# Odd mixer of a two-block transformer on one core: the mean squares of a head group are taken one unit ahead of the product with their root

## The chip, the cores and the metric

The kernel runs on one core of a Trainium2 chip. The metric is the device time of one execution in microseconds (us), the median of several runs. TensorE is called PE here (its weight load PEld), VectorE DVE, ScalarE ACT, GpSimd POOL and SyncE SP, as in the profile.

## What is computed

Two blocks of two layers each act on x (512 tokens by 1024). The layers are an even mixer, memory cross attention and a feed-forward network, an odd mixer with the same two behind it, and then the four parts of the second block. The change lies in the odd mixer of the first block, which is differential attention with a norm per head:

```python
def diff_attention(q, k, v, lam):          # per block of 128 queries
    s = jnp.einsum('bqhcd,bkhcd->bhcqk', qi, k).astype(jnp.float32) * scale
    p = jax.nn.softmax(s, axis=-1)
    a = p[:, :, 0] - lam * p[:, :, 1]
    return jnp.einsum('bhqk,bkhe->bqhe', a.astype(v.dtype), v)

def odd_mixer(x, w_in, lam_p, subln_g, w_out, lam_init):
    q, k, v = jnp.split(x @ w_in, 3, axis=-1)
    q, k = rope(q), rope(k)                # 8 heads x 2 parts of 64
    ...
    o = diff_attention(q, k, v, lam)       # 8 heads of 128
    o = rms_norm(o, subln_g) * (1.0 - lam_init)
    return o.reshape(B_, S, C_WIDTH) @ w_out
```

rms_norm divides each head's 128 values by the root of their mean square plus a small constant.

## The kernel before

The program is a chain of ten stages. Inside a stage each engine runs its own in-order list of instructions, and semaphores tie the lists together. Projections take fp32 weights as a sum of two rounded parts (`whi`, `wlo`), which POOL or ACT make from panels that SP loads; PE then does three products for each (L480 to L482). Before a stage's attention, and after it, `phase_end` makes PE, ACT and DVE wait for one another (L454).

The attention of the odd mixer is cut into 32 units u, one for each pair of query block and head (u // 8 is the block, u % 8 the head). Four units make a group g, so there are 8 groups, and the output of a group is one PSUM bank (banks 6 and 7 in turn). The loops of the three engines go over a step i, and each handles different units in it:

- PE (`pe_units`): scores of unit i (L1582, two parts, into PSUM banks 0 and 1 or 2 and 3, free once the exponentials of unit i - 2 are done), four transposes of the weights of unit i - 3 (L820), then the four products with v for unit i - 4 (L834).
- ACT (`act_units`): the copy of unit i - 3's transposed weights to SBUF (L847), for one unit in four the squares of a whole group into `d_sq` (L1489), then the two exponentials of unit i (L1477).
- DVE (`dve_units`): `stat(i)` takes the maxima of unit i (L1543) and then does `combine(i - 1)`: a reciprocal (L1531), a small product for the ratio (L1532) and the difference of the two softmaxes into `d_a` (L1537).

At the step 6 units behind the last unit of a group, which is i = 9, 13, 17, 21, 25 and 29 for groups 0 to 5, DVE also calls `store(g)` behind `stat`. It sums the squares (L1554), forms the squared row sum times the constant (L1555), adds the two up (L1557) and so releases POOL, which raises four numbers per partition to the power -0.5 (L1571). DVE waits for that, and multiplies the group's PSUM bank by the result into `d_row` (L1560). Groups 6 and 7 are stored when the 32 units are through. POOL prepares no weights between the first and the last of its eight roots: they stand in its list ahead of the next panel.

The next use of a group's bank is the product with v of the first unit two groups on, at PE's step i = 4g + 12; it waits for `o_out`. After the last store, `phase_end` releases the transposes of `d_row` (L567).

Of the kernel before, what the change touches and what calls it, by code (L numbers as in the profile page):

```python
# [53 lines left out]
def build(nc, a, out, stages):  # L54
    with ExitStack() as ctx:
        sems = {}

        def sem(name):
            sems[name] = ctx.enter_context(nc.semaphore(name))
            return sems[name]  # L60
# [60 lines left out]
        def pcol(name, i=0, n=None):  # L121
            o, w = PAR[name]
            return par[:, o + i:o + (w if n is None else i + n)]
# [180 lines left out]
        pv_done = sem("pv_done")  # L304
# [146 lines left out]
        def phase_end(eng, me):  # L451

            n_phase[me][0] += 1
            eng.drain().then_inc(phase[me], 1)  # L454
            for other in ("pe", "act", "dve"):
                if other != me:
                    eng.wait_ge(phase[other], n_phase[me][0])
# [121 lines left out]
        def dve_turn(dve, dst_hi, dst_lo, k0, blocks, bank, t, gain=None):  # L579
            n_turn["dve"] += 1  # L580
            dve.wait_ge(turned, n_turn["dve"])
            dve.wait_ge(hi_ready, n_turn["dve"])
            for b in range(0, blocks, 4):
                lo, hi = (dst[:, k0 + b:k0 + b + 4, 128 * t:128 * t + 128] for dst in (dst_lo, dst_hi))
                src = PS[:, bank + b // 4, :].rearrange("p (k c) -> p k c", k=4)
                if gain is None:
                    m = dve.tensor_tensor(lo, src, hi.bitcast(F32), ALU.subtract)
                else:
                    m = dve.scalar_tensor_tensor(out=lo, in0=src, scalar=gain, in1=hi.bitcast(F32),
                                                 op0=ALU.mult, op1=ALU.subtract)  # L590
            m.then_inc(lo_ready, 1)
# [175 lines left out]
        def evacuations(eng, me, jobs, f, after=lambda j: None):  # L767

            done = {"act": evac_act, "dve": evac_dve}[me]
            for j in jobs:  # L770
                if j.eng == me:
                    eng.wait_ge(proj_ready, j.ready)
                    f(j).then_inc(done, 1)
                    after(j)


        class Units:
# [4 lines left out]
            behind = 4  # L782
# [66 lines left out]
                if i < A.n:  # L849
                    exps(i)  # L850

        def dve_units(dve, A, stats_, store):

            todo = []
            behind = A.behind
            for i in range(A.n + behind + 1):
                if i < A.n:
                    stats_(i)
                    if A.last_of(i):
                        todo.append((i, A.group(i)))  # L860
                while todo and (todo[0][0] + behind <= i or i >= A.n):
                    u, g = todo.pop(0)
                    dve.wait_ge(pv_done, A.u0 + u + 1)
                    store(g, A.ob(u)).then_inc(o_out, 1)
# [168 lines left out]
        def stage_even(st, jobs):  # L1033
# [151 lines left out]
            def dve(dve, step):  # L1185
# [156 lines left out]
                def store(g, bank):  # L1342
# [4 lines left out]
                                             PS[:, bank, :].rearrange("p (h d) -> p h d", h=8),  # L1347
                                             rec[:, 8 * g:8 * g + 8].unsqueeze(2).to_broadcast([P, 8, 64]), ALU.mult)
                dve_units(dve, A, stat, store)
                phase_end(dve, "dve")  # L1350
                dve_rows(dve, 0, KD)
# [79 lines left out]
        def stage_odd(st, jobs):  # L1431
            A = Units(8 * NT, lambda u: 4, [0, 2], [4, 5], [6, 7], lambda u: u // 4, exp_done,
                      lambda u: d_a[:, u % 3, :], lambda u: d_pt[:, u % 2, :], lambda u: u % 4 == 3)
            A.behind = 6
            chunk = lambda c: slice(128 * c, 128 * c + 128)
            swapped, swap_read = S_("rope_swapped"), S_("rope_swap_read")
            rope_jobs = [j for j in jobs if j.name in "qk"]
# [3 lines left out]
            rms_cols = lambda g: [rec[:, o:o + 4] for o in (8 * (g % 2), 8 * (g % 2) + 4)]  # L1441
# [55 lines left out]
            def dve(dve, step):  # L1497

                lv = pcol("lam").rearrange("p (a b d) -> p a b d", a=2, b=2)
                step(dve.tensor_tensor(lam_tmp, lv[:, :, 0, :], lv[:, :, 1, :], ALU.mult))  # L1500
                dve.tensor_reduce(scol[:, 16:18], lam_tmp, AX_X, ALU.add).then_inc(lam_in, 1)
                dve.wait_ge(lam_exp, 1)
                step(dve.tensor_tensor(scol[:, 20:21], scol[:, 19:20], scol[:, 18:19], ALU.subtract))
                step(dve.tensor_scalar(scol[:, 21:22], scol[:, 20:21], -LAM_INIT, None, ALU.add))
                step(dve.tensor_scalar(gain, pcol("subln_g"), 1.0 - LAM_INIT, None, ALU.mult))
                dve.memset(rec[:, 16:20], -0.5)
                dve.wait_ge(*loads["rope"])

                def evac(j):
                    for c in range(2):  # L1510
                        n = j.i + c + (8 if j.name == "k" else 0)
                        dst = (d_qT if j.name == "q" else d_kT)[:, j.i + c, :]
                        dve.wait_ge(swapped, n + 1)
                        step(dve.scalar_tensor_tensor(out=dst, in0=PS[:, 2 * j.slot[0] + c, :],
                                                      scalar=0.125 if j.name == "q" else 1.0,
                                                      in1=d_cs[:, 0, :], op0=ALU.mult, op1=ALU.mult))
                        dve.tensor_tensor(d_tmp[:, 0, :], d_sw[:, n % 2, :], d_cs[:, 1, :], ALU.mult).then_inc(swap_read, 1)
                        dve.wait_ge(swap_read, n + 1)
                        m = dve.tensor_tensor(dst, dst, d_tmp[:, 0, :], ALU.add)
                        if c == 0:  # L1520
                            step(m)

                    return m
                evacuations(dve, "dve", jobs, evac)
                phase_end(dve, "dve")

                def combine(u):
                    dve.wait_ge(exp_done, A.u0 + u + 1)

                    ratio = scol[:, 24 + u % 2:25 + u % 2]  # L1530
                    step(dve.reciprocal(ratio, rsum[:, 2 * u + 1:2 * u + 2]))  # L1531
                    step(dve.scalar_tensor_tensor(out=ratio, in0=ratio, scalar=scol[:, 21:22],  # L1532
                                                  in1=rsum[:, 2 * u:2 * u + 1], op0=ALU.mult, op1=ALU.mult))
                    if u >= 3:

                        dve.wait_ge(pt_psum, A.u0 + u - 2)
                    dve.scalar_tensor_tensor(out=d_a[:, u % 3, :], in0=d_p[:, u % 3, 1, :], scalar=ratio,  # L1537
                                             in1=d_p[:, u % 3, 0, :], op0=ALU.mult, op1=ALU.add).then_inc(p_ready, 1)

                def stat(u):  # L1540
                    dve.wait_ge(s_ready, A.u0 + u + 1)
                    n = 2 * (u % 32)
                    dve.tensor_reduce(nmx[:, n:n + 2], PS[:, 2 * (u % 2):2 * (u % 2) + 2, :], AX_X, ALU.max, negate=True)\  # L1543
                        .then_inc(stat_ready, 1)
                    if u >= 1:
                        combine(u - 1)
                    if u == A.n - 1:
                        combine(u)

                def store(g, bank):  # L1550
                    s0, ms, rstd_ = rsum[:, 8 * g:8 * g + 8:2], *rms_cols(g)
                    heads = lambda ap: ap.rearrange("p (h d) -> p h d", h=4)
                    dve.wait_ge(sq_done, g + 1)
                    dve.tensor_reduce(ms, heads(d_sq[:, g % 2, :]), AX_X, ALU.add).then_inc(sq_in, 1)  # L1554
                    step(dve.scalar_tensor_tensor(out=rstd_, in0=s0, scalar=EPS, in1=s0, op0=ALU.mult, op1=ALU.mult))  # L1555
                    dve.wait_ge(sq_in, g + 1)
                    dve.scalar_tensor_tensor(out=ms, in0=ms, scalar=1.0 / 128, in1=rstd_, op0=ALU.mult, op1=ALU.add)\  # L1557
                        .then_inc(rms_in, 1)
                    dve.wait_ge(rms_root, g + 1)
                    return dve.tensor_tensor(heads(d_row[:, g // 2, 512 * (g % 2):512 * (g % 2) + 512]), heads(PS[:, bank, :]),  # L1560
                                             rstd_.unsqueeze(2).to_broadcast([P, 4, 128]), ALU.mult)
                dve_units(dve, A, stat, store)
                phase_end(dve, "dve")
                for t in range(NT):
                    dve_turn(dve, xT_hi, xT_lo, 0, KD, 2 * t, t, gain)
# [848 lines left out]
```

## Time and profile before

| quantity | value |
|---|---|
| median of 3 runs | 3089.56 us (3088.67 to 3089.89) |
| the profiled execution, its own time | 3092.29 us |
| its span | 3090.5 us |
| busy shares of the span | PE 95%, PEld 80%, DVE 29%, ACT 24%, POOL 55% |
| mean granted clock of PE | 0.977 of full speed |
| the odd mixer's attention | from about 1052 to 1154 us of the span |

The busy shares are means over ten stages with different limits. The 100 us of the attention have to be read by themselves.

### The profile page before, as it was taken

The numbers are of one execution on the slowest core, as the hardware profiler recorded it, in microseconds if no ns is written. First come the engines' busy times: TensorE is split into PE (matmuls) and PEld (weight loads), VectorE is DVE, ScalarE is ACT, GpSimd is POOL, SyncE is SP. The second block draws the span as 40 slices with busy tenths as digits, with TensorE's granted clock in tenths as the row PEclk, the third lists the DMA queues.
The fourth block names the chain that finished last, engine by engine and source line by source line (L and its number), as shares of the span: only waits on it lengthen the run. The fifth ranks groups of instructions, "written<-read, shape, count | busy, mean of one in ns | idle before, by whom it ended". The sixth has DMA issues, their size and how long they took to land.

```text
span 3090.5 us, 35458 instructions
## 1 busy us (share of the span) xinstructions
PE 2951.2 (95%) x14760; PEld 2460.0 (80%) x14760; DVE 907.9 (29%) x1436; ACT 727.0 (24%) x1438; POOL 1706.4 (55%) x1433
## 2 busy tenths in 40 slices
PE   8988999999999989999999999899999998999998
PEld 7776878888888658788888887788888886788887
DVE  3745303211025473032110221732110237521102
ACT  2225313101024363231010221442100133321001
POOL 5830471666656514716666566536666565466663
PEclk9998999999999999999999999999999998899999
DMA  4321331333223202413222333003222231032222
GB/s 146 113 102 35 99 135 39 112 101 101 96 82 116 69 15 100 132 42 109 96 96 96 95 104 96 1 15 123 95 96 96 96 103 55 20 118 96 96 96 82
DMA packets 184548, 271.20 MB, mean 88 GB/s; under 512 B 6708, under 2 KB 145972, under 8 KB 184388
## 3 DMA queue, kind: packets, MB, share of 16 engines
q1 hardware_dynamic: 174240, 243.28, 24.0%
q10 hardware_dynamic: 10148, 25.66, 2.4%
q8 instruction: 116, 1.90, 0.3%
q14 instruction: 44, 0.36, 0.0%
HBM read 266.79 MB, written 2.13 MB: 87 GB/s over the span
## 4 chain that ended last, share of the span: by engine, by line
PE 79%; DVE 8%; POOL 5%; ACT 3%; DMA 3%; issue 1%; ACTq 0%; DVEq 0%; POOLq 0%
PE PS L480 23%; PE PS L482 23%; PE PS L481 23%; POOL wlo L2230 4%; PE PS L834 3%; PE PS L567 2%; PE PS L820 1%; DVE a_qk L1223 1%; DVE nmx L1543 1%; PE PS L975 1%; PE PS L1420 1%; ACT whi L606 1%; PE PS L1916 0%; DMA raw<-mem_wkv 0%; DVE d_a L1537 0%
## 5 line engine op out<-in xcount | busy, mean ns | idle before, releaser
L2230 POOL TENSOR_TENSOR wlo<-raw,whi 128x512 fp32r<-128x512 f32 x920 | 1194.9, 1331 | 509.6 <-ACT whi L606 509.6
L480 PE MATMUL PS<-xT_hi,whi 128*128 128x512 f32 (+1 forms) x2304 | 850.1, 369 | 20.5 <-POOL wlo L2230 20.2
L482 PE MATMUL PS<-xT_hi,wlo 128*128 128x512 f32 (+1 forms) x2304 | 846.3, 367 | 0.0
L481 PE MATMUL PS<-xT_lo,whi 128*128 128x512 f32 (+1 forms) x2304 | 845.9, 367 | 0.0
L2223 POOL TENSOR_SCALAR whi<-raw 128x1024 fp32r<-128x1024 f32 x388 | 414.9, 1088 | 691.4 <-DMA raw<-ffn_w 227.2
L480 PEld LDWEIGHTS PS<-xT_hi,whi 128*128 128x128 f32 x2304 | 438.3, 190 | 95.3 <-POOL wlo L2230 13.3
L481 PEld LDWEIGHTS PS<-xT_lo,whi 128*128 128x128 f32 x2304 | 438.6, 190 | 70.7 <-issue 1.0
L482 PEld LDWEIGHTS PS<-xT_hi,wlo 128*128 128x128 f32 x2304 | 438.5, 190 | 70.2
L1018 DVE TENSOR_TENSOR htmp<-sil,PS 128x512 f32<-128x512 f32 x88 | 56.5, 683 | 804.4 <-ACT sil L1003 804.4
L480 PE MATMUL PS<-whi,h_hi 128*128 128x512 f32 x704 | 274.9, 391 | 1.9 <-POOL wlo L2230 1.9
L482 PE MATMUL PS<-whi,h_lo 128*128 128x512 f32 x704 | 274.0, 389 | 0.0
L481 PE MATMUL PS<-wlo,h_hi 128*128 128x512 f32 x704 | 273.9, 389 | 0.0
L480 PE MATMUL PS<-whi,xT_hi 128*128 128x512 f32 x672 | 265.8, 396 | 5.5 <-DVE s_kT L2084 2.7
L482 PE MATMUL PS<-whi,xT_lo 128*128 128x512 f32 x672 | 262.8, 391 | 0.0
L481 PE MATMUL PS<-wlo,xT_hi 128*128 128x512 f32 x672 | 262.8, 391 | 0.0
L1003 ACT ACTIVATE sil<-PS 128x512 f32<-128x512 f32 x88 | 47.9, 597 | 812.8 <-PE PS L482 812.8
L708 DVE SCALAR_TENSOR_TENSOR x_row<-x_row,PS 128x1024 f32<-128x1024 f32 x40 | 48.8, 1221 | 562.5 <-PE PS L482 561.8
L606 ACT ACTIVATE whi<-raw 128x1024 fp32r<-128x1024 f32 x72 | 72.1, 1051 | 477.6 <-DMA raw<-ffn_w 179.0
L480 PEld LDWEIGHTS PS<-whi,h_hi 128*128 128x128 f32 x704 | 132.1, 188 | 30.7 <-POOL wlo L2230 3.6
L480 PEld LDWEIGHTS PS<-whi,xT_hi 128*128 128x128 f32 x672 | 127.0, 189 | 34.9 <-POOL wlo L2230 4.8
L482 PEld LDWEIGHTS PS<-whi,h_lo 128*128 128x128 f32 x704 | 132.1, 188 | 27.6
L481 PEld LDWEIGHTS PS<-wlo,h_hi 128*128 128x128 f32 x704 | 132.2, 188 | 27.2
(355 smaller groups left out, 3154.2 us busy)
## 6 DMA issues: line engine op xcount, KB each, us to landing
raw<-ffn_w SPq DMA_DIRECT2D x66, 1024.0 KB, 5.1
raw<-ffn_w_gu SPq DMA_DIRECT2D x44, 1024.0 KB, 5.0
raw<-ffn_w_down SPq DMA_DIRECT2D x22, 1024.0 KB, 5.0
raw<-mem_wkv SPq DMA_DIRECT2D x16, 1024.0 KB, 5.3
raw<-even_w_in SPq DMA_DIRECT2D x14, 1024.0 KB, 5.2
raw<-ev_w_in SPq DMA_DIRECT2D x14, 1024.0 KB, 5.3
raw<-odd_w_in SPq DMA_DIRECT2D x12, 1024.0 KB, 5.1
raw<-od_w_in SPq DMA_DIRECT2D x10, 1024.0 KB, 5.1
```

Of the source, the lines that this page charges most:

```text
L480: pe.matmul(o, lhs[0], rhs[0], start=start, stop=False, skip_group_check=True)
L481: pe.matmul(o, lhs[0], rhs[1], start=False, stop=False, skip_group_check=True)
L482: return pe.matmul(o, lhs[1], rhs[0], start=False, stop=stop, skip_group_check=True)
L567: m = pe.transpose(PS[:, bank + b // 4, 128 * (b % 4):128 * (b % 4) + 128], src[:, 128 * b:128 * b + 128], ident)
L606: act.activation(whi[b][:, cs], raw[b][:, cs], ACT.Copy).then_inc(panel_hi_act, 1)
L708: step(dve.scalar_tensor_tensor(out=xt, in0=xt, scalar=ALPHA, in1=two_banks(t), op0=ALU.mult, op1=ALU.add, accum_out=zsum[:, t:t + 1]))
L820: m = pe.transpose(PS[:, A.ptb(u), 128 * k:128 * k + 128], A.p(u)[:, 128 * k:128 * k + 128], ident)
L834: m = pe.matmul(PS[:, A.ob(u), c0:c0 + dv], A.pt(u)[:, 128 * k:128 * k + 128], v, start=k == 0, stop=k == A.nk(u) - 1, skip_group_check=True)
L1003: act.activation(sil[:, i % 2, :], PS[:, 2 * j.slot[0] + c, :], ACT.Silu).then_inc(sil_ready, 1)
L1018: m = dve.tensor_tensor(htmp[:, i % 2, :], sil[:, i % 2, :], PS[:, 2 * j.slot[1] + c, :], ALU.mult)
L2223: pool.tensor_scalar(whi[b][:, cs], raw[b][:, cs], 1.0, 1.0, ALU.mult, ALU.mult).then_inc(panel_hi, 1)
L2230: m = pool.tensor_tensor(wlo[b][:, cs], raw[b][:, cs], whi[b][:, cs].bitcast(F32), ALU.subtract)
```

## The change

`dve_units` gets a further function, `prepare`, which it calls at the step where `store` was called before; `store` is called one step later, since `A.behind` goes from 6 to 7. In the odd mixer the work of `store` up to L1557 becomes `mean_squares`, passed as `prepare`; what is left in `store` is the wait for POOL's root and the product. After the last unit, the two remaining groups are both prepared before the first of them is stored. The other stages pass no `prepare` and keep their order.

```diff
--- before.py
+++ after.py
@@ -849,15 +849,21 @@
                 if i < A.n:
                     exps(i)
 
-        def dve_units(dve, A, stats_, store):
-
-            todo = []
+        def dve_units(dve, A, stats_, store, prepare=None):
+
+            todo, to_prepare = [], []
             behind = A.behind
             for i in range(A.n + behind + 1):
                 if i < A.n:
                     stats_(i)
                     if A.last_of(i):
                         todo.append((i, A.group(i)))
+                        to_prepare.append((i, A.group(i)))
+
+                while prepare and to_prepare and (to_prepare[0][0] + behind - 1 <= i or i >= A.n):
+                    u, g = to_prepare.pop(0)
+                    dve.wait_ge(pv_done, A.u0 + u + 1)
+                    prepare(g)
                 while todo and (todo[0][0] + behind <= i or i >= A.n):
                     u, g = todo.pop(0)
                     dve.wait_ge(pv_done, A.u0 + u + 1)
@@ -1431,7 +1437,7 @@
         def stage_odd(st, jobs):
             A = Units(8 * NT, lambda u: 4, [0, 2], [4, 5], [6, 7], lambda u: u // 4, exp_done,
                       lambda u: d_a[:, u % 3, :], lambda u: d_pt[:, u % 2, :], lambda u: u % 4 == 3)
-            A.behind = 6
+            A.behind = 7
             chunk = lambda c: slice(128 * c, 128 * c + 128)
             swapped, swap_read = S_("rope_swapped"), S_("rope_swap_read")
             rope_jobs = [j for j in jobs if j.name in "qk"]
@@ -1547,19 +1553,23 @@
                     if u == A.n - 1:
                         combine(u)
 
-                def store(g, bank):
+                heads = lambda ap: ap.rearrange("p (h d) -> p h d", h=4)
+
+                def mean_squares(g):
                     s0, ms, rstd_ = rsum[:, 8 * g:8 * g + 8:2], *rms_cols(g)
-                    heads = lambda ap: ap.rearrange("p (h d) -> p h d", h=4)
                     dve.wait_ge(sq_done, g + 1)
                     dve.tensor_reduce(ms, heads(d_sq[:, g % 2, :]), AX_X, ALU.add).then_inc(sq_in, 1)
                     step(dve.scalar_tensor_tensor(out=rstd_, in0=s0, scalar=EPS, in1=s0, op0=ALU.mult, op1=ALU.mult))
                     dve.wait_ge(sq_in, g + 1)
                     dve.scalar_tensor_tensor(out=ms, in0=ms, scalar=1.0 / 128, in1=rstd_, op0=ALU.mult, op1=ALU.add)\
                         .then_inc(rms_in, 1)
+
+                def store(g, bank):
+                    rstd_ = rms_cols(g)[1]
                     dve.wait_ge(rms_root, g + 1)
                     return dve.tensor_tensor(heads(d_row[:, g // 2, 512 * (g % 2):512 * (g % 2) + 512]), heads(PS[:, bank, :]),
                                              rstd_.unsqueeze(2).to_broadcast([P, 4, 128]), ALU.mult)
-                dve_units(dve, A, stat, store)
+                dve_units(dve, A, stat, store, mean_squares)
                 phase_end(dve, "dve")
                 for t in range(NT):
                     dve_turn(dve, xT_hi, xT_lo, 0, KD, 2 * t, t, gain)
```

## Rows read from the trace of the kernel before

**Rows 1.** Chain that ended last, the whole span: shares by line.

```profile
PE PS L480 23%; PE PS L482 23%; PE PS L481 23%; POOL wlo L2230 4%; PE PS L834 3%; PE PS L567 2%; PE PS L820 1%; DVE a_qk L1223 1%; DVE nmx L1543 1%; PE PS L975 1%; PE PS L1420 1%; ACT whi L606 1%; PE PS L1916 0%; DMA raw<-mem_wkv 0%; DVE d_a L1537 0%
```

**Rows 2.** The same chain between 1081 and 1141 us.

```profile
by line: DVE nmx L1543 37.8%; DVE d_a L1537 19.1%; POOL rec L1571 10.2%; issue 8.2%; DVE scol L1532 7.7%; DVE d_row L1560 6.9%; DVE rec L1554 6.8%; DVE scol L1531 2.7%; DVE rec L1557 1.7%; DVE rec L1555 0.8%
```

**Rows 3.** By stretch: us, busy PE, PEld, DVE, ACT, POOL (x), PEclk, DMA share, GB/s.

```profile
1111.00:1141.00 30.00, 27.14 (x172) 17.54 (x170) 25.80 (x53) 21.72 (x56) 3.02 (x3) 1.00 0.00 1
...
1154.00:1156.00 2.00, 1.93 (x9) 1.96 (x10) 0.00 (x0) 0.00 (x0) 0.00 (x0) 0.50 0.39 76
```

**Rows 4.** DVE in order of time: start, duration, [idle before <- releaser].

```profile
1101.54 1.22 DVE L1543 TENSOR_REDUCE nmx<-PS 128x2 f32<-128x1024 f32 x1
...
1102.86 0.22 DVE L1532 SCALAR_TENSOR_TENSOR scol<-scol,rsum 128x1 f32<-128x1 f32 x1
1103.12 0.75 DVE L1537 SCALAR_TENSOR_TENSOR d_a<-d_p,scol 128x512 f32<-128x512 f32 x1
1103.79 0.68 DVE L1554 TENSOR_REDUCE rec<-d_sq 128x4 f32<-128x512 f32 x1
...
1104.58 0.16 DVE L1557 SCALAR_TENSOR_TENSOR rec<-rec 128x4 f32<-128x4 f32 x1
1105.86 0.69 DVE L1560 TENSOR_TENSOR d_row<-PS,rec 128x512 f32<-128x512 f32 x1 [1.12 <-POOL rec L1571]
1106.47 1.21 DVE L1543 TENSOR_REDUCE nmx<-PS 128x2 f32<-128x1024 f32 x1
...
1115.45 0.68 DVE L1554 TENSOR_REDUCE rec<-d_sq 128x4 f32<-128x512 f32 x1
```

**Rows 5.** Who waited for whom, 1053 to 1155 us: in total, times, longest.

```profile
DVE d_row L1560 <- POOL rec L1571: 9.0, 8, 1.1
```

**Rows 6.** POOL's roots: duration ns min/median/max, first and last start.

```profile
L1571 POOL TENSOR_TENSOR rec<-rec x8: 1007/1008/1030, 1081.5 to 1152.1; 128x4 f32<-128x4 f32 x8
```

**Rows 7.** PE in order of time: scores at the first store, two later steps.

```profile
1079.55 1.13 PE L1582 MATMUL PS<-d_kT,d_qT 64*128 64x512 f32 x4
...
1109.22 1.13 PE L1582 MATMUL PS<-d_kT,d_qT 64*128 64x512 f32 x4 [1.43 <-ACT d_p L1477]
1110.28 0.66 PE L820 MATMUL PS<-par,d_a 128*128 128x128 f32 x4
1110.77 1.06 PE L834 MATMUL PS<-d_v,d_pt 128*128 128x128 f32 x8
1111.76 1.13 PE L1582 MATMUL PS<-d_kT,d_qT 64*128 64x512 f32 x4
```

**Rows 8.** DVE: the first store, unit 30's maxima, the tail.

```profile
1081.23 0.16 DVE L1557 SCALAR_TENSOR_TENSOR rec<-rec 128x4 f32<-128x4 f32 x1
...
1083.14 1.21 DVE L1543 TENSOR_REDUCE nmx<-PS 128x2 f32<-128x1024 f32 x1
...
1141.45 1.21 DVE L1543 TENSOR_REDUCE nmx<-PS 128x2 f32<-128x1024 f32 x1
...
1151.91 0.16 DVE L1557 SCALAR_TENSOR_TENSOR rec<-rec 128x4 f32<-128x4 f32 x1
1153.19 0.69 DVE L1560 TENSOR_TENSOR d_row<-PS,rec 128x512 f32<-128x512 f32 x1 [1.12 <-POOL rec L1571]
```

**Rows 9.** DVE while POOL prepares weights.

```profile
1058.63 1.21 DVE L1543 TENSOR_REDUCE nmx<-PS 128x2 f32<-128x1024 f32 x1
...
1061.11 1.73 DVE L1537 SCALAR_TENSOR_TENSOR d_a<-d_p,scol 128x512 f32<-128x512 f32 x1
```

**Rows 10.** POOL at that time, in order of time.

```profile
1056.89 5.39 POOL L2230 TENSOR_TENSOR wlo<-raw,whi 128x512 fp32r<-128x512 f32 x4
```

**Rows 11.** POOL's costliest group on the page, count | busy, mean ns | idle.

```profile
L2230 POOL TENSOR_TENSOR wlo<-raw,whi 128x512 fp32r<-128x512 f32 x920 | 1194.9, 1331 | 509.6 <-ACT whi L606 509.6
```

**Rows 12.** PE behind the attention, in order of time.

```profile
1154.07 6.45 PE L567 MATMUL PS<-par,d_row 128*128 128x128 f32 x32 [3.70 <-DVEq L454]
1160.36 1.91 PE L567 MATMUL PS<-par,mem_row 128*128 128x128 f32 x16
```

## The prediction, made before the changed kernel was run

> **What bounds the kernel now.** I read the chain that ended last first. Over the whole span it is PE's weight products, 23% on each of three lines [rows 1]; the attention that the change touches is a small part. So I asked for the same chain in 1081 to 1141 us, the middle of the odd mixer's attention [rows 2]. There it never runs over PE: DVE's maxima have 37.8%, the difference L1537 19.1%, and POOL's root L1571, which works on four numbers per partition, 10.2%. All that DVE does is on the path, and so is DVE's wait for POOL. PE is close behind: 27.14 us busy in 30, at full granted clock [rows 3]. The first thing to find out is therefore how much PE leaves.
>
> Then DVE in order of time over one group [rows 4]. From the maxima at 1106.47 to the mean squares at 1115.45 lie four units back to back: 8.98 us, 2.245 each. What a group adds, from 1103.79 to 1106.47, is 2.68 us: the mean squares (L1554 to the start of L1557, 0.79), L1557 itself, 1.12 us of idle time until POOL's root is there, and the product's slot, 0.61 (1105.86 to 1106.47; it runs 0.69, and the next instruction starts 0.08 before its end). The period of a group is 8.98 + 2.68 = 11.66 us. The table of waits has the idle time eight times, 9.0 us in all, and the roots are alike, 1007 to 1030 ns [rows 5, 6].
>
> PE in the same stretch [rows 7]: a step (scores, transposes, products with v) takes 2.54 us (1109.22 to 1111.76) when PE waits for nothing, thus 10.16 us for four. PE sits idle 1.43 us once per group, ahead of the scores at 1109.22. They wait for the exponentials of the unit whose maxima began at 1106.47, which come 2.75 us behind that start.
>
> **The change, part by part.** No instruction is added or removed; no transfer or queue of SP moves. POOL's eight roots stay where they are in its list and are released by the same instruction. What moves is the product L1560, with its wait: one unit later on DVE. With call names: i = 9, 13, ..., 29 have the mean squares behind `stat(i)`, and the product now comes behind `stat(i + 1)`.
>
> *DVE's new period.* Four units 8.98, mean squares up to the start of L1557 0.79, the slot of L1557, and the product's slot 0.61. The trace doesn't show L1557 with anything but a wait behind it. Its slot is at least 0.08 us (it runs 0.16, and an instruction that depends on nothing starts 0.08 before its predecessor's end, as behind the product); at most I take 0.20, a start after its end with a small gap. I take 0.10, nearer the lower end, as the next instruction, the maxima of the next unit, needs nothing of it. That gives 8.98 + 0.79 + 0.10 + 0.61 = 10.48 us instead of 11.66: 1.18 us less per group (1.20 and 1.08 at the two ends of the slot).
>
> *Is the root there in time?* The product that waits for it now starts 1.28 us behind the start of L1557 (1104.58 to 1105.86), so the root, 1.01 us of work, is done by then. In the new order the product's turn comes 0.10 + 2.24 = 2.34 us behind it [rows 4, 6]. So 1.06 us is left, and the stall is gone, not shortened. The work that hides the root is a whole unit of DVE.
>
> *Does DVE find its next scores?* Count from the start of the maxima right behind the mean squares (unit A, then B, C, D). DVE's starts become A 0, B 2.855 (the product now lies between), C 5.10, D 7.345, next A 10.48. Scores of C can begin at 2.75, those of D at 2.855 + 2.75 = 5.605, those of the next A a step later at 8.145, of B at 10.685, and of the next C at 13.225 or 10.48 + 2.75 = 13.23. Scores take 1.13 [rows 7], so they are ready at 3.88, 6.74, 9.28 and 11.82, against maxima at 5.10, 7.345, 10.48 and 13.335. The smallest margin is 0.6 us. The pattern closes on itself, DVE still ends last, and PE's 10.16 us stay below. The reduction in period is not cut short by PE.
>
> *The bank.* The product frees the bank one unit later. PE wants it at its step 4g + 12, whose scores begin 2.75 behind the maxima of A (unit 4g + 10); the products with v come 1.55 later by [rows 7] (1109.22 to 1110.77), at 4.30. The product is done at 2.245 + 0.69 = 2.94. 1.3 us is left.
>
> *How often.* Groups 0 to 5 are stored within the loop: six times. For the first, DVE's next maxima start 0.10 behind 1081.23, at 1081.33, instead of at 1083.14; their scores, begun at 1079.55, are ready at 1080.7 [rows 7, 8]. Unit 30's maxima then start at 1081.33 + 5 x 10.48 = 1133.7 instead of 1141.45, and, as the product now follows them, unit 31's at 1136.6 instead of 1141.45 + 2.245 = 1143.7. So unit 31 is 7.1 us early, 6 x 1.18, and everything behind it follows from its exponentials.
>
> *The tail.* Groups 6 and 7 gain nothing: group 6's product goes behind group 7's mean squares, into the time between 1151.91 + 0.10 and 1153.19 in which DVE waits for the last root [rows 8]. It needs 0.69 of 1.18 us. The last product, which releases the next stage, starts when the last root is there, as before.
>
> *Beside POOL.* The root used to run while DVE stood still; now it runs beside the maxima. While POOL made weights, an L1543 took 1.21 us, as alone (1.21, 1.22), and an L1537 1.73 instead of 0.75 [rows 4, 9, 10]. The maxima read PSUM, L1537 two tensors in SBUF. So the instruction that now lies beside the root is of the kind that pays nothing. The next of the other kind, L1532, starts 1.32 us behind the maxima (1101.54 to 1102.86), 1.42 behind L1557's start, and the root is done at 1.28: 0.14 us to spare. By the Trainium skill, "SBUF — State Buffer", section "Who interferes with whom", a DVE instruction with two SBUF inputs contends with a GpSimd instruction that reads SBUF, while one with at most one SBUF input, and a reduction, doesn't. The trace agrees (1.73 against 0.75, 1.21 against 1.21), and the page would leave the sum as it is so long as those 0.14 us last; it speaks against this change only where the root runs into L1532.
>
> *Behind the stage.* PE, POOL, ACT and SP all wait for the stage's end: POOL for its eighth root, SP for a panel that PE frees. What follows should shift as a whole. Nothing that I found there waits for a clock of its own.
>
> **The sum.** 6 x 1.18 = 7.1 us off the profiled execution: 3092.29 - 7.1 = 3085.2 (span 3083.4). The median of the runs lies 2.73 below the profiled execution, so 3089.56 - 7.1 = 3082.5. 0.2% is 6.2 us (3083.4), about what a measurement of this kernel can tell from no change; the forecast lies 0.9 us past it.
>
> **The rivals.**
>
> *A small loss in each group.* The slot of L1557 is 0.20, which leaves 6 x 1.08 = 6.5 us, and besides the root at times touches L1532, or the waits that now lie between other instructions cost something. At 0.1 to 0.17 us more a group the gain is 5.9 to 5.5: 3083.7 to 3084.1, within 0.2%. For it: 0.14 us is little. Against: two waits lie between L1537 and L1554, and L1554 still starts 0.08 before L1537's end (1103.12 + 0.75 against 1103.79) [rows 4].
>
> *The root runs into L1532.* If each of the six makes it last as beside the weights, I price it by L1537's extra, 1.73 - 0.75 = 0.98: 7.1 - 5.9 = 1.2, 3088.4. Against: the root is 1.03 at most, and it would hold DVE only for what is left of it.
>
> *The gain is lost behind the stage,* to a load or a pass that doesn't shift: 3089.6. Against: POOL's 3.02 us in the 30 are three roots and nothing else, and no load moves there (DMA share 0.00) [rows 3], so neither is ahead of PE by more at the stage's end than before.
>
> *PE's clock falls once more or once less.* Behind the attention PE is idle 3.70 us; its granted clock then is 0.50, the 1.2 GHz level, and 32 transposes take 6.45 us where 16 at the full level take 1.91 [rows 3, 12]: 6.45 - 3.82 = 2.6 us. One fall more gives 3085.1, one fewer 3079.9. In the loop PE's longest idle time, 1.43 us, left the clock at 1.00 [rows 3, 7], and it gets shorter: 10.48 - 10.16 = 0.32 per group.
>
> *Slower.* The root, no longer alone, becomes slow beside DVE's maxima. It has 1.06 us to spare, then each group loses what it exceeds; at 1.01 + 1.06 + 1.18 = 3.25 us the change is worth nothing, and beyond 4.3 us the kernel is slower by more than 0.2%. A root of 5 us gives 3089.56 + 6 x 1.75 = 3100.1. For it: a root beside DVE work was never seen. Against: POOL's weight instructions beside DVE's full load took 5.39 us for four, 1.35 each, where their mean over the kernel is 1.33, so no such factor shows [rows 10, 11].
>
> **How the numbers follow.** Forecast 0.66; a small loss 0.12; the root in L1532 0.05; lost behind the stage 0.04; one fall more 0.06, one fewer 0.04; slower 0.03. Faster by over 0.2%: 0.66 + 0.04 = 0.70. Within 0.2%: 0.12 + 0.05 + 0.04 + 0.06 = 0.27. Slower: 0.03. The likeliest case alone spans 3081.3 to 3083.4: the slot's ends give 3082.4 to 3083.1, and the runs before spread by 1.2 us. The range takes in the small loss and one fall more: 3080.3 to 3085.2, which leaves 0.16 out.
>
> **What would show it.** DVE's period falls from 11.66 to 10.4 to 10.6 us; L1560's wait for POOL vanishes in six of eight places and stays once in the tail; unit 30's maxima start near 1133.7; L1543 beside the root takes 1.21 to 1.23 and L1532 0.22; PE's idle time ahead of its scores falls to about 0.3 us per group; the transposes behind the attention start near 1147.0 instead of 1154.07. The forecast would be wrong with an L1532 above 0.3, a root above 1.1, an idle time of DVE ahead of L1543, or a stage that gains 7 us in a kernel that does not.

## The result, and the profile after

| | before | after |
|---|---|---|
| median, first comparison | 3093.69 us (20 runs, 3085.46 to 3100.76) | 3088.16 us (20 runs, 3081.67 to 3093.54) |
| ratio after / before | | 0.9982, 95% interval 0.9974 to 0.9990 |
| profiled execution, its span | 3090.5 us | 3088.7 us |

The median moved by -5.5 us, where -7.1 was forecast; the interval is -8.0 to -3.1 us. The measured 3088.16 lies outside the range of 3080.3 to 3085.2. The two profiled spans differ by 1.8 us only. So there are two questions: did the change do what it was said to do, and where do the missing 1.6 us of the median, or 5.3 of the profile, come from?

First DVE in order of time over one group, as in [rows 4].

```profile
1091.44 0.68 DVE L1561 TENSOR_REDUCE rec<-d_sq 128x4 f32<-128x512 f32 x1
1092.04 0.15 DVE L1562 SCALAR_TENSOR_TENSOR rec<-rsum 128x4 f32<-128x4 f32 x1
1092.23 0.16 DVE L1564 SCALAR_TENSOR_TENSOR rec<-rec 128x4 f32<-128x4 f32 x1
1092.31 1.22 DVE L1549 TENSOR_REDUCE nmx<-PS 128x2 f32<-128x1024 f32 x1
1093.45 0.15 DVE L1537 RECIPROCAL scol<-rsum 128x1 f32<-128x1 f32 x1
1093.63 0.22 DVE L1538 SCALAR_TENSOR_TENSOR scol<-scol,rsum 128x1 f32<-128x1 f32 x1
1093.89 0.75 DVE L1543 SCALAR_TENSOR_TENSOR d_a<-d_p,scol 128x512 f32<-128x512 f32 x1
1094.56 0.69 DVE L1570 TENSOR_TENSOR d_row<-PS,rec 128x512 f32<-128x512 f32 x1
1095.16 1.22 DVE L1549 TENSOR_REDUCE nmx<-PS 128x2 f32<-128x1024 f32 x1
...
1101.90 0.68 DVE L1561 TENSOR_REDUCE rec<-d_sq 128x4 f32<-128x512 f32 x1
```

The line numbers have moved: L1549 are the maxima (L1543 before), L1561 to L1564 the mean squares, L1570 the product. No instruction has idle time ahead of it. The slot of L1564 is 0.08 us (1092.23 to 1092.31), the product's 0.60, and the period 1101.90 - 1091.44 = 10.46 us, against 11.66. The maxima beside the root take 1.22 and L1538 0.22. One group differs, the first: its period is 10.64 us (1080.80 to 1091.44), as once, behind the first mean squares, the difference waits for the small product. The first group of the kernel before has no such wait (11.68 us against 11.66). Its cause is not known.

```profile
1083.44 0.75 DVE L1543 SCALAR_TENSOR_TENSOR d_a<-d_p,scol 128x512 f32<-128x512 f32 x1 [0.22 <-DVE scol L1538]
```

The waits of the stretch say the same; before, the line read 9.0 us and eight times [rows 5]. The one that is left is in the tail, where the last root is waited for.

```profile
DVE d_row L1570 <- POOL rec L1581: 0.6, 1, 0.6
```

The chain between 1082 and 1135 us, beside [rows 2]:

```profile
by line: DVE nmx L1549 38.5%; issue 14.0%; DVE d_a L1543 12.0%; DVE scol L1538 7.4%; DVE d_row L1570 6.5%; PE PS L1592 5.3%; DVE rec L1561 5.1%; PE PS L834 3.4%; DVE scol L1537 2.6%; PE PS L820 2.2%; ACT d_p L1483 1.7%; DVE rec L1564 1.2%; 
```

POOL is gone from it, and PE has come in for the first time, with 5.3 + 3.4 + 2.2 = 10.9%. In order of time, all of PE's share lies behind 1129.26; up to unit 27's maxima at 1126.6 the chain runs over DVE alone, and from there over PE, which has three steps on end, to the last products with v. So PE and DVE are now nearly tied: PE's four steps of 2.54 are 10.16 of the 10.46 us. One step of PE after the change, and where it still stops for a moment (1096.71 + 1.06 = 1097.77, next start 1097.91), to be read beside [rows 7]:

```profile
1095.15 1.13 PE L1592 MATMUL PS<-d_kT,d_qT 64*128 64x512 f32 x4
1096.21 0.66 PE L820 MATMUL PS<-par,d_a 128*128 128x128 f32 x4
1096.71 1.06 PE L834 MATMUL PS<-d_v,d_pt 128*128 128x128 f32 x8
1097.91 1.13 PE L1592 MATMUL PS<-d_kT,d_qT 64*128 64x512 f32 x4
```

The tail went as laid out: group 6's product fits into the time in which DVE waits for the last root. The last product starts 9.5 us behind unit 31's maxima, as before.

```profile
1145.17 0.16 DVE L1564 SCALAR_TENSOR_TENSOR rec<-rec 128x4 f32<-128x4 f32 x1
1145.28 0.69 DVE L1570 TENSOR_TENSOR d_row<-PS,rec 128x512 f32<-128x512 f32 x1
1146.53 0.69 DVE L1570 TENSOR_TENSOR d_row<-PS,rec 128x512 f32<-128x512 f32 x1 [0.56 <-POOL rec L1581]
```

Then I cut both traces at the same points of the program (a stage ends at its fourth L678) and put beside each stage the time that PE spent at the 1.2 GHz level in it. "Unit 9 to 31" is the time from the start of unit 9's maxima to that of unit 31's, in which all six stores of the loop lie.

| stretch | before, us (at 1.2 GHz) | after, us (at 1.2 GHz) |
|---|---|---|
| unit 9 to 31 | 65.51 (0) | 58.42 (0) |
| odd mixer's stage | 296.4 (20.5) | 287.5 (10.2) |
| even mixer's stage | 366.6 (30.7) | 368.5 (37.5) |
| cross attention behind the odd mixer | 181.6 (0.0) | 184.0 (6.8) |
| first stage of the second block | 339.9 (20.5) | 342.7 (23.9) |
| all but the odd mixer's stage | 2794.1 (121.6) | 2801.2 (138.9) |

The loop lost 7.09 us, as forecast. The rest of the kernel took 7.1 us more, and each stage that is longer by 1 us or more, the three in the table, has more time at the lower clock. That can be chance (PE's clock falls more or less often from one execution to the next) or an effect of the change. One profile of each can't tell.

### The profile page after: what moved, and what is told of

Read it like the earlier page. It is cut to its first block, busy times and chain, and to the rows that moved or that the text cites. A ratio compares the mean times of both kernels' runs of the same rounds, so it can differ in the third digit from the quotient of the medians.

```text
span 3088.7 us, 35466 instructions
## 1 busy us (share of the span) xinstructions
PE 2952.1 (96%) x14760; PEld 2461.5 (80%) x14760; DVE 910.0 (29%) x1436; ACT 726.2 (24%) x1438; POOL 1703.8 (55%) x1433
## 3 DMA queue, kind: packets, MB, share of 16 engines
q1 hardware_dynamic: 174240, 243.28, 23.9%
## 4 chain that ended last, share of the span: by engine, by line
PE 80%; DVE 8%; POOL 5%; ACT 3%; DMA 2%; issue 2%; DVEq 0%; ACTq 0%; POOLq 0%
PE PS L480 23%; PE PS L481 23%; PE PS L482 23%; POOL wlo L2240 4%; PE PS L834 3%; PE PS L820 2%; PE PS L567 2%; DVE a_qk L1229 1%; PE PS L981 1%; DVE nmx L1549 1%; PE PS L1426 1%; ACT whi L606 1%; DMA raw<-mem_wkv 1%; PE PS L1926 0%; ACT ln_sq L675 0%
## 5 line engine op out<-in xcount | busy, mean ns | idle before, releaser
L480 PEld LDWEIGHTS PS<-whi,h_hi 128*128 128x128 f32 x704 | 132.1, 188 | 30.7 <-POOL wlo L2240 3.6
```

The lines of the kernel that those rows point to most:

```text
L480: pe.matmul(o, lhs[0], rhs[0], start=start, stop=False, skip_group_check=True)
```

## Experiments

All ratios are to runs of the kernel before on the same chip, taken in the same call.

**The two kernels again, twice.** No edit. The first two, and then, on another chip, two more:

> The kernel before, unchanged, as a measure of the measurement. Theory A (the change takes 7 us out of the odd mixer's attention in every execution, and what else differs between two executions is the number and length of PE's stretches at the 1.2 GHz level): ratio to before 1.000 within 0.002 (6 us), single runs spread over 10 to 15 us; in the profile the stretch from the maxima of unit 9 to those of unit 31 is again 65.5 us within 0.1, while the time of other stages moves by up to 3 us together with their low-clock time. Theory B (part of the 7 us is given back behind the stage by the change itself): the other stages of this run agree with the first profile of before within 0.5 us.

> The changed kernel once more. Theory A: unit 9 to unit 31 again 58.4 us within 0.1; the time of the other stages differs from the first profile of after by up to 3 us each, in both directions, and goes with their low-clock time; ratio between 0.9960 and 0.9995, around 0.9977. Theory B: the even mixer, the second cross attention and the first stage of the second block are again 1.9, 2.4 and 2.8 us longer than in the first profile of before.

> The changed kernel a third time, beside the next two on one chip. If the change is worth 7.1 us in every execution and the first comparison only drew an unlucky set: ratio to before between 0.9965 and 0.9985, unit 9 to unit 31 58.4 us. If part of it is given back elsewhere on some chips: ratio 0.9985 or above.

> The kernel before a third time: ratio 1.000 within 0.0013, unit 9 to unit 31 65.5 us, and a median near 3094 rather than 3089.6 if the three runs shown before the prediction were low by chance.

| run | ratio (95%) | median, runs | unit 9 to 31 | odd stage (at 1.2 GHz) | all else (at 1.2 GHz) |
|---|---|---|---|---|---|
| before, first profile | | 3093.69, 20 | 65.51 | 296.4 (20.5) | 2794.1 (121.6) |
| e1_before_again | 1.0003 (0.9991 to 1.0016) | 3096.18, 12 | 65.52 | 294.8 (10.2) | 2802.3 (139.3) |
| e10_before_third | 0.9996 (0.9986 to 1.0007) | 3092.77, 11 | 65.52 | 294.7 (10.2) | 2802.4 (139.3) |
| after, first profile | 0.9982 (0.9974 to 0.9990) | 3088.16, 20 | 58.42 | 287.5 (10.2) | 2801.2 (138.9) |
| e2_after_again | 0.9968 (0.9957 to 0.9978) | 3085.04, 12 | 58.42 | 287.4 (13.7) | 2799.9 (129.1) |
| e9_after_third | 0.9978 (0.9967 to 0.9989) | 3086.08, 7 | 58.42 | 287.3 (13.7) | 2796.9 (125.6) |

The kernel before has the long rest too (2802.3 and 2802.4), and its cross attention then takes 183.7 and 183.5 us with 6.8 at the lower level, where the first profile had 181.6 with none. So it does not take the change to make the rest longer: it varies by up to 8.3 us in one and the same kernel, and the first profile of before was a good one. The mean of the three is 2799.6 before and 2799.3 after. What the change does between unit 9 and unit 31 is the same to 0.01 us in each of the three. Theory B, that the change gives part back elsewhere, has nothing left that speaks for it.

Over all the 13 executions profiled in this study the rest lies between 2793.5 and 2804.0 us, and goes with the time at the lower level (correlation 0.86, 0.24 us of time for each us at that level; 0.87 and 0.31 without the longest). That is a correlation; one such stretch is taken away by an edit below, in e5. What starts such a stretch is seen in some places only. In the cross attention, the weights for one product landed later in the first profile of the changed kernel than in the first of the kernel before: ACT, which rounds them, waited 7.76 us for the load instead of 6.24, POOL behind ACT 5.80 us instead of 4.26, and PE was busy for 10.12 of 14 us there instead of 11.63; this is POOL in the profile of before and in that of after.

```profile
1244.81 9.99 POOL L2230 TENSOR_TENSOR wlo<-raw,whi 128x512 fp32r<-128x512 f32 x8 [4.26 <-ACT whi L606]
```

```profile
1239.25 4.97 POOL L2240 TENSOR_TENSOR wlo<-raw,whi 128x512 fp32r<-128x512 f32 x4 [5.80 <-ACT whi L606]
```

That differs from one execution to the next in each kernel, and can't be laid to the change: ACT's wait for that load was 7.04 us in both later profiles of the kernel before, and 7.58 and 6.44 in those of the changed one.

All runs of the two kernels together: before 3093.84 us (116 runs, a tenth below 3088.5, a tenth above 3098.7), after 3086.60 us (39 runs). The difference of the medians is -7.2 us (95% interval by resampling, -8.9 to -5.8), thus 0.23%.

**One half of the change alone.**

```diff
 # the kernel before
-            A.behind = 6
+            A.behind = 7
```

> One half of the change alone: the kernel before with A.behind 7, but mean squares and product still together, one unit later. The split is what hides the root: period 11.66, wait of the product 1.12 us as before, unit 9 to unit 31 65.5 us, ratio 1.000 within 0.0015. Rival (the distance from the group's end matters, for instance through the squares of ACT or the bank): a shorter wait or another period.

Measured: ratio 0.9999 (0.9988 to 1.0010). DVE in order of time has the wait as before, one unit later:

```profile
1096.45 0.17 DVE L1557 SCALAR_TENSOR_TENSOR rec<-rec 128x4 f32<-128x4 f32 x1
1097.74 0.69 DVE L1560 TENSOR_TENSOR d_row<-PS,rec 128x512 f32<-128x512 f32 x1 [1.12 <-POOL rec L1571]
```

Its mean squares start at 1095.66 and again at 1107.33, a period of 11.67 us as before. Unit 9 to 31 took 66.15, 0.6 more than expected, with six stores in it as before. The trace places them at the first store: from unit 9 to unit 10 DVE goes at PE's pace, 2.54 us instead of the 2.24 of the later units, and at the store L1557 waits once for L1555, 0.39 us. The distance alone gains nothing; the unit between the two halves does.

**The root twice, in each kernel.** POOL does each root twice, the first time into a tile that nobody reads:

```diff
 for g in range(8):
     ...
+    pool.tensor_tensor(d_tmp[:, 0, 16 * g:16 * g + 4], ms, rec[:, 16:20], ALU.pow)
     pool.tensor_tensor(rstd_, ms, rec[:, 16:20], ALU.pow).then_inc(rms_root, 1)
```

> The kernel before with POOL's root done twice per group, the first time into a scratch tile. The root as a stall on the path: each of 8 groups is about 1.0 us longer, the wait of the product grows from 1.12 to about 2.1 us, period 12.6 to 12.7 instead of 11.66, unit 9 to unit 31 5 x 1.0 + 1.0 = 6 us longer (71.5), whole kernel 8 us slower. Rival (the root is not on the path): no change of the period.

> The changed kernel with POOL's root done twice per group. Theory A: the two roots end about 2.3 us behind the start of L1564, the product's turn is 2.3 us behind it, so the period grows by at most 0.1 (10.46 to 10.56) and only the tail grows, by 1.0; against the run of the changed kernel alone 1 to 2 us slower. Rival (a root beside DVE's two-input instructions holds them up): the ratio product L1538 grows from 0.22 us toward 1 us in six groups, the period to about 11.3, 5 us slower.

Before, with two roots: ratio 1.0041 (1.0027 to 1.0056), thus +12.7 us (8.4 to 17.3; the medians are 10.6 apart), more than the 8 expected, and unit 9 to 31 took 74.10 us, not 71.5. The table of waits has `DVE d_row L1560 <- POOL rec L1573` at 16.8 us, eight times, 2.1 each, so the wait itself grew by 1.0 as said. The rest is PE:

```profile
1110.99 1.70 PE L1584 MATMUL PS<-d_kT,d_qT 64*128 64x512 f32 x4 [2.41 <-ACT d_p L1477]
1112.62 1.12 PE L820 MATMUL PS<-par,d_a 128*128 128x128 f32 x4
1113.54 1.68 PE L834 MATMUL PS<-d_v,d_pt 128*128 128x128 f32 x8
1115.14 1.13 PE L1584 MATMUL PS<-d_kT,d_qT 64*128 64x512 f32 x4
```

```profile
1125.00:1127.00 2.00, 2.00 (x5) 0.50 (x5) 1.73 (x4) 1.69 (x5) 0.00 (x0) 0.52 0.04 8
```

The first fence is PE in order of time, the second the busy times and the granted clock (0.52) of a stretch. With 2.14 to 2.41 us idle per group, PE's clock falls within the loop, twice, and the scores take 1.70 us instead of 1.13. The two periods with a fall are 13.98 and 14.00 us, the others 12.64 to 12.67, and that is where the loop's surplus lies. Here the longer stall cost its own length and, through PE's idle time, PE's clock too.

After, with two roots: unit 9 to 31 took 58.49 us instead of 58.42, ratio 0.9972 (0.9959 to 0.9985), not to be told from the changed kernel's. One wait for POOL is left, in the tail, 1.5 us. A second root of 1 us costs 8.6 us in the loop before and 0.07 after: the root is covered. This is DVE and POOL over the same time in that run:

```profile
1092.47 0.16 DVE L1564 SCALAR_TENSOR_TENSOR rec<-rec 128x4 f32<-128x4 f32 x1
...
1093.88 0.22 DVE L1538 SCALAR_TENSOR_TENSOR scol<-scol,rsum 128x1 f32<-128x1 f32 x1
1094.13 0.75 DVE L1543 SCALAR_TENSOR_TENSOR d_a<-d_p,scol 128x512 f32<-128x512 f32 x1
1094.81 0.69 DVE L1570 TENSOR_TENSOR d_row<-PS,rec 128x512 f32<-128x512 f32 x1
```

```profile
1092.72 1.01 POOL L1582 TENSOR_TENSOR d_tmp<-rec 128x4 f32<-128x4 f32 x1 [8.63 <-DVE rec L1564]
1093.69 1.01 POOL L1583 TENSOR_TENSOR rec<-rec 128x4 f32<-128x4 f32 x1
```

The second root runs from 1093.69 to 1094.70, across all of L1538 and most of L1543, and these take 0.22 and 0.75 us, as alone. So the rival of the prediction that a root holds up L1532 (now L1538) finds no support here.

**The root four times, in the changed kernel.** The same edit with three extra roots.

> The changed kernel with POOL's root done four times per group. The cover is one unit of DVE, 2.34 us from the start of L1564, and four roots end 0.24 + 3 x 0.97 + 1.01 = 4.2 us behind it: the product waits 1.8 to 1.9 us per group, period 12.3, unit 9 to unit 31 69 to 70 us, the tail 2.9 us longer, in all 13 to 15 us slower than the changed kernel, and more if PE's idle time, then about 2 us per group, lets its clock fall as in the run with two roots in the kernel before. The ratio product L1538 stays at 0.22 us if a root holds up DVE's two-input instructions no more than it did with two roots.

Measured: ratio 1.0034 (1.0023 to 1.0045), +10.5 us on the kernel before and so about 17.7 on the changed one; unit 9 to 31 took 70.61.

```profile
1099.59 0.75 DVE L1543 SCALAR_TENSOR_TENSOR d_a<-d_p,scol 128x512 f32<-128x512 f32 x1
1102.29 0.69 DVE L1570 TENSOR_TENSOR d_row<-PS,rec 128x512 f32<-128x512 f32 x1 [1.94 <-POOL rec L1583]
```

The cover ends where it was said to: a wait of 1.94 us. The whole is 3 to 5 us more than expected. The stage has 20.5 us at the lower level where the changed kernel had 10.2 to 13.7, none of it in the loop: PE's idle time of 2.0 us per group comes in two pieces there, 1.39 and 0.62. And the late product now holds PE, which wants the bank (the table of waits has `PE PS L834 <- DVE d_row L1570` at 4.6 us, six times). L1538 is at 219 ns in the median of 32, so three roots on end do not disturb it. The other way round there is a small effect:

```profile
1085.50 3.22 POOL L1582 TENSOR_TENSOR d_tmp<-rec 128x4 f32<-128x4 f32 x3 [17.84 <-DVE rec L1564]
...
1098.18 3.03 POOL L1582 TENSOR_TENSOR d_tmp<-rec 128x4 f32<-128x4 f32 x3 [8.48 <-DVE rec L1564]
...
1157.71 2.96 POOL L1582 TENSOR_TENSOR d_tmp<-rec 128x4 f32<-128x4 f32 x3 [5.59 <-DVE rec L1564]
```

Three roots take 2.96 us in the tail, where no L1543 is beside them. In the loop the third starts while L1543 runs, and it takes 1.08 us instead of 1.01, in the first group 1.24. So a root that starts inside L1543 is held up a little, by 0.07 to 0.23 us.

**PE kept busy where it waits.** Transposes into PSUM banks that nobody reads: 32 behind the last product (e5); in e8 and e11 also 16 between the scores of units 1 and 2.

```diff
 # e5, e8, e11: behind pe_units
+for n in range(32):
+    pe.transpose(PS[:, 0, 128 * (n % 4):128 * (n % 4) + 128], d_a[:, 0, 0:128], ident)
 phase_end(pe, "pe")
 # e8, e11: in scores(u, bank)
+for n in range(16 if u == 1 else 0):
+    pe.transpose(PS[:, 4, 128 * (n % 4):128 * (n % 4) + 128], d_v[:, 0, 0:128], ident)
```

> The changed kernel with 32 transposes of d_a into PSUM bank 0, which nobody reads, put behind PE's last product of the odd mixer's attention, where PE stands idle for 3.7 us. The clock as the cause of what differs between executions: no stretch at the 1.2 GHz level behind this attention, the 32 transposes of d_row take 3.5 to 3.8 us instead of 4.5 to 6.5, the stage is 1.5 to 3 us shorter than in the changed kernel (287.4), and unit 9 to unit 31 stays at 58.4. Rival (the level falls for another reason): a stretch at the lower level stands there all the same.

> The changed kernel with the 32 transposes behind the attention and 16 more between the scores of unit 1 and those of unit 2, where PE waits 2.1 us for the first exponentials. If the short idle times at the attention's start (2.2 and 2.1 us) bring PE's clock down there, the stretch of 3.4 to 10 us at the 1.2 GHz level at its start shrinks or goes, and the stage is another 0 to 3 us shorter than with the first fill alone; whole kernel 3 to 6 us faster than the changed one. Rival (the first of the two idle times is enough to bring it down): the stretch stays and the time is that of the first fill.

> The changed kernel with both fills, on the same chip as the changed kernel alone. If PE's stretch at the lower level behind the attention is what the fills save: no such stretch behind the attention, the stage 1.5 to 2 us shorter than in the changed kernel of this call, ratio 0.0003 to 0.0010 below its ratio. If the gain goes into the wait for the load of mem_row, which the first fill showed (1.2 to 1.4 us): both ratios equal within 0.0005.

Behind the attention of the changed kernel, PE's transposes and its clock (0.50):

```profile
1147.41 5.35 PE L567 MATMUL PS<-par,d_row 128*128 128x128 f32 x32 [3.77 <-DVEq L454]
```

```profile
1148.00:1150.00 2.00, 2.00 (x11) 2.00 (x11) 0.00 (x0) 0.69 (x2) 0.00 (x0) 0.50 0.66 182
```

The same of e5:

```profile
1143.85 3.66 PE L1601 MATMUL PS<-par,d_a 128*128 128x128 f32 x32
1147.78 3.68 PE L567 MATMUL PS<-par,d_row 128*128 128x128 f32 x32 [0.28 <-DVEq L454]
1152.68 1.97 PE L567 MATMUL PS<-par,mem_row 128*128 128x128 f32 x16 [1.22 <-DMA mem_row<-mem]
```

```profile
1148.00:1150.00 2.00, 2.00 (x21) 2.00 (x20) 0.00 (x0) 1.12 (x2) 0.00 (x0) 1.00 0.61 100
```

The lower level is gone and the transposes take 3.68 instead of 5.35 us. A new wait for the load of `mem_row`, which ACT issues only once the phase has ended, takes 1.22 us back, and two waits for DVE (0.21 and 0.32) are gone: the first weight product starts 6.70 us behind the first of these transposes instead of 7.85. The stage is 286.1 us (287.3 to 287.5 without), and 285.5 and 286.2 with both fills, so 1.2 to 1.9 less, in one profile each. By the clock: e5 0.9963 (0.9951 to 0.9975), e8 0.9959 (0.9947 to 0.9971), e11 0.9971 (0.9960 to 0.9982), beside the changed kernel's 0.9978 on e11's chip. All three are faster than the kernel before. That they are faster than the changed one is seen for the stage in the profiles, and not shown for the whole: the intervals overlap. Of the start's fill, e8 still had 6.8 us at the lower level at the attention's start and e11 none; it is not settled.

## Why the prediction was right or wrong

*The mechanism and the gain of the loop: right, the last 0.1 us by luck.* The period was forecast as 10.48 us and is 10.46; the loop gains 7.09 us where 7.1 was said, to 0.01 us in three profiles of each kernel. DVE kept being the last in the chain up to unit 27 (behind it PE was, by a tie that cost nothing), the root came in time, the tail gained nothing more, the maxima beside the root cost nothing, and the stage's gain reached the end of the kernel: -7.2 us over 116 and 39 runs. The slot of L1557, bounded by 0.08 and 0.20, is 0.08. That 7.09 lies so close to 7.1 is partly luck. A group gains 1.21 us and not 1.18 (11.66 less 10.44 to 10.46), which makes 7.26 for six, and the first group loses 0.19 of it, by the wait of 0.22 us at 1083.44 that the prediction did not have.

*The level: wrong.* The failed step is in **The sum**: "The median of the runs lies 2.73 below the profiled execution, so 3089.56 - 7.1 = 3082.5". 3089.56 is a median of three executions. That of 116 is 3093.84, 4.3 us higher; only 21 of the 116 are at or below 3089.9, where all three lay. With it the same sum gives 3086.7, against 3086.60 of 39 runs. In the first comparison alone, 4.1 us of the distance between 3082.5 and 3088.16 are the level (3093.69 - 3089.56); the other 1.6 are within that comparison's interval of -8.0 to -3.1 us.

*The width: wrong in the same way.* "The runs before spread by 1.2 us" was taken for the spread of the kernel. That spread is 10 us from tenth to tenth. The profiled execution, at 3092.29 us, was on the table as a fourth and lay 2.4 us above the highest of the three. The range of 3080.3 to 3085.2 was made of mechanisms of the attention only, whose terms are good to 0.1 us, while what decides the number in an execution lies in the other nine stages: 2793.5 to 2804.0 us. The profile of before showed the source [rows 12], and I read it too narrowly: I took one fall of PE's clock, behind this attention, as the only one to vary, at 2.6 us. The whole program spends 125.5 to 166.1 us at the lower level, in seven or eight of its ten stages, and this sum goes with what varies.

*The chances.* Faster by over 0.2% had 0.70, with a forecast 0.9 us beyond that bound. The first comparison ended at 0.18%, within 0.2%; the pooled runs at 0.23%. A forecast that close to a bound, with differences of the medians of 5.5, 9.9 and 6.8 us in the three comparisons (ratios 0.9982, 0.9968 and 0.9978), should have stood nearer to even.

*The rivals.* The root that runs into L1532: excluded by e4 and e7. The prediction priced it by L1537's extra; the trace of before has L1532 itself beside POOL's weight passes, 1.12 us instead of 0.22, nearly the same extra:

```profile
1059.95 1.12 DVE L1532 SCALAR_TENSOR_TENSOR scol<-scol,rsum 128x1 f32<-128x1 f32 x1
```

So L1532 can be held up, and it is not by a root. A slow root: 1007 to 1028 ns in the profile after, 1.01 beside DVE's work. A gain lost behind the stage: the repeated profiles show no sign of it, and the pooled -7.2 us (-8.9 to -5.8) leaves room for 1.3 us at most. A small loss per group: none beyond the first group's 0.19 us. PE's clock: the one rival that mattered, and it was priced for one place.

*The page.* By the Trainium skill, "SBUF — State Buffer", section "Who interferes with whom", a DVE instruction with two SBUF inputs contends with a GpSimd instruction that reads SBUF. Beside the weights this kernel's rows agree (0.75 to 1.73 us, and 0.22 to 1.12 for L1532). Beside a root that reads four numbers per partition and began first they don't: 0.22 and 0.75 us, as alone. By the Trainium skill, "SBUF — State Buffer", section "SBUF: two separate sides", whichever of two such instructions starts first has the shared pair for the whole instruction, and the other one blocks. A root lasts 1.01 us, and by that L1543 would have had to wait until 1094.70 in e4, which it didn't. Where L1543 began first, in e7, the root did take 0.07 to 0.23 us longer, so in this direction the trace agrees in part. The measurement decides, and the 0.14 us "to spare" of the prediction was no margin that anything hung on.

## What to carry to other kernels

A wait on another engine's short answer can be filled with one whole unit of the waiting engine's own work: put the question and the use of the answer one unit apart, then check the three things that move with it, the next input, the buffer that comes free later and the tail. Such a sum, made from slots (start to start) rather than durations, was good to 0.2 us in 7 here, part by part, and to 0.01 in the sum. For a number in absolute time the level and the spread of the runs count more than the mechanism: with three runs, take the profile's low-clock time as a sign that the level may sit several us off, and make the range that wide.

## What was not expected

- A kernel of 3.1 ms that runs alone on one core varies by 10 us between tenths of its executions. In 13 profiles the part that no edit touched varied by 10.5 us, along with PE's time at the 1.2 GHz level.
- Idle times of 1.43 us per group left PE's clock up; with 2.14 to 2.41 us per group it fell twice in the loop of e3, and a 1.0 us longer wait thus cost 8.6 us in six groups instead of 6. In e7, with 1.39 and 0.62 us apart in each group, it did not fall in the loop.
- A root on POOL, 1.01 us for 128x4, doesn't hold up a two-input DVE instruction beside it (0.22 and 0.75 us), while weight passes of 128x512 make the same L1537 take 1.73 and the 128x1 of L1532 1.12.
